# Moving the query-key product of a gated DeltaNet stage from the second step to the last level of the triangular inversion

## Chip, cores and metric

The kernel runs on one core of one Trainium2 chip. The metric is the device time of one execution in microseconds (us). The core has a matrix engine (PE, TensorE), a vector engine (DVE, VectorE), an activation engine (ACT, ScalarE), GpSimd (POOL) and a queue engine (SP) that issues the transfers. PE writes into eight banks of PSUM, called `bank[0]` to `bank[7]` here. DVE and ACT read the banks and write to SBUF.

## What is computed

The reference is one step of a hybrid layer on 640 tokens (512 latent, 128 of the prompt): an input projection, a bidirectional gated DeltaNet branch, a Hyena branch by FFT, gates and output projection, then a mixture of 16 experts. The change touches the DeltaNet branch, whose core is this (four heads, two scan directions):

```python
def chunk_gated_delta(q, k, v, g, beta, s0):
    gc = jnp.cumsum(g, -1)
    decay = jnp.exp(jnp.where(incl, gc[..., :, None] - gc[..., None, :], -jnp.inf))
    kb = k * beta[..., None]
    lower = jnp.where(strict, jnp.einsum('bhncd,bhnsd->bhncs', kb, k) * decay, 0.0)
    rhs = jnp.concatenate([v * beta[..., None], kb * jnp.exp(gc)[..., None]], -1)
    sol = lax.linalg.triangular_solve(eye + lower, rhs, left_side=True, lower=True, unit_diagonal=True)
    u, w = sol[..., :dv], sol[..., dv:]
    a_intra = jnp.einsum('bhncd,bhnsd->bhncs', q, k) * decay
    def step(s, xs):
        qi, ki, ui, wi, gi, ai = xs
        v_new = ui - jnp.einsum('bhck,bhkv->bhcv', wi, s)
        o = (jnp.einsum('bhck,bhkv->bhcv', qi * jnp.exp(gi)[..., None], s)
             + jnp.einsum('bhcs,bhsv->bhcv', ai, v_new))
```

`a_intra`, the product of queries and keys times the decay, is what is moved. It is needed only for the output `o`, after the triangular system is solved.

## The kernel before

The program is written engine by engine, each with its own list of instructions and waits on counting semaphores; nothing reorders them but what the code says. The DeltaNet stage walks over five positions (`p` = 0 to 4), each a tile of 128 tokens. At each position both scan directions are worked on in turn (`r` = 0 forward, `r` = 1 backward), each with four banks of its own, `bank[4 * r + b]`, `b` = 0 to 3.

At a position PE first transposes the matrix L (step LN, line 465). Then the inverse of the triangular matrix is built up by doubling over levels 1 to 6 (`LEVELS` = 7). A level is a relay between three engines: PE makes the product W (step `W{lev}`, bank 0), ACT copies it to `dW` (line 1125), PE multiplies it both ways (steps `MM{lev}` and `MU{lev}`, banks 1 and 2), and DVE blends the results into `dMh` and `dUh` by masks (line 1585, steps `PM{lev}` and `P{lev}`). The two directions alternate, so that one's copies lie beside the other's products. Level 6, the last, has no MM and works on half of the partitions; DVE copies the result into `dU` (line 1645, step U). Then follow WT, V (both need the inverse), VN (DVE, line 1649), the outputs OS, and the first products of the next position (R and KK).

At level 1 of each position, DVE also still has the outputs of the position before to finish (`outputs(p - 1, r)`, lines 1564, 1567 and 1576: the output tile and the new state). PE's first MM of each direction waits for them (`dn_o{r}`). The query-key product QK stands at level 1 on PE, behind W of each direction, in bank 3; DVE multiplies it with the decay into `dAT` (line 1634). The key transposes KT (line 475) use the same bank at level 3.

All products of the stage are recorded at line 534, the helper that issues a matmul; a float32 product leaves two records, so QK of one direction (four heads) is `x8` and W of one direction (four heads, two halves) is `x16`. In the names of the records, `front` is the region of most work tiles, `misc` holds `dW`, `hbuf` in this stage holds keys and queries, `dec` the decays, `ck` constants.

Step names are turned into semaphore values by the tables `PES`, `ACTS` and `DVE` at the end of the file.

Of the kernel before, what the change touches and what calls it, by code (L numbers as in the profile page):

```python
# [29 lines left out]
ALU = mybir.AluOpType  # L30
# [3 lines left out]
P = 128  # L34
# [7 lines left out]
E = 16  # L42
# [130 lines left out]
def build(nc, T, O):  # L173

    ctx = ExitStack()
    with ctx:
# [248 lines left out]
        def delta_pe(pe, mm):  # L425
# [30 lines left out]
            for p in range(NT):  # L456
# [9 lines left out]
                for lev in range(1, LEVELS - 1):  # L466
                    for r in range(2):
                        dve(r, f"PM{lev - 1}")
                        in_halves(r, 0, 0, lambda hh, half, o: mm(o, dLnT[r][half, hh, half], dMh[r][half, hh, :])).then_inc(sem(f"dn_pe{r}"), 1)
                        if lev == 1:  # L470
                            act(r, "EG")
                            heads(r, 3, lambda hh, o: mm(o, tile(p, r, kT, hh), tile(p, r, qT, hh))).then_inc(sem(f"dn_pe{r}"), 1)
                        if lev == KT_LEVEL:
                            dve(r, "AT")
                            heads(r, 3, lambda hh, o: pe.transpose(o, tile(p, r, kT, hh), ident)).then_inc(sem(f"dn_pe{r}"), 1)  # L475
                    for r in range(2):
                        if lev == 1 and p:
                            pe.wait_ge(sem(f"dn_o{r}"), 5 * p)
                        act(r, f"W{lev}")
                        dve(r, f"P{lev - 1}")  # L480
                        in_halves(r, 1, 0, lambda hh, half, o: mm(o, dUh[r][half, hh, :], dW[r][half, hh, :])).then_inc(sem(f"dn_pe{r}"), 1)
                        in_halves(r, 2, 0, lambda hh, half, o: mm(o, dW[r][half, hh, :], dUh[r][half, hh, :])).then_inc(sem(f"dn_pe{r}"), 1)
                for r in range(2):
                    dve(r, f"PM{LEVELS - 2}")
                for hh in range(HEADS):
                    for r in range(2):
                        a, z = halves[r], halves[1 - r]
                        i = mm(bank[4 * r][z, HB * hh:HB * hh + HB], dLnT[r][a, hh, z], dMh[r][a, hh, :])
                        if hh == HEADS - 1:
                            i.then_inc(sem(f"dn_pe{r}"), 1)  # L490
                for r in range(2):
                    act(r, f"W{LEVELS - 1}")
                    dve(r, f"P{LEVELS - 2}")
# [37 lines left out]
        def _(pe):  # L531
# [348 lines left out]
            pe.wait_ge(sem("list_T"), 1)  # L880
            mm(bank[5][0:E, 0:P], list_T[:, E:2 * E], C("flip"))
            mm(bank[5][0:E, P:2 * P], list_T[:, 2 * E:3 * E], ident).then_inc(sem("list_back"), 1)
# [373 lines left out]
        def _(dve):  # L1256
# [352 lines left out]
            for p in range(NT):  # L1609
# [13 lines left out]
                for lev in range(1, LEVELS - 1):  # L1623
# [6 lines left out]
                    for r in range(2):  # L1630
                        t = TILE[r][p]
                        if lev == 1:
                            pe_(r, "QK")
                            ds[r].add(V.tensor_tensor(dAT[r], bank4(r, 3), dD[r], ALU.mult))
# [11 lines left out]
                for r in range(2):  # L1646
                    pe_(r, "V")
                    for hh in range(HEADS):
                        ds[r].add(V.tensor_scalar(dVN[r][:, hh, :], bank[4 * r][:, P * hh:P * hh + P],
                                                  d_beta[:, x(p, r, hh):x(p, r, hh) + 1], None, ALU.mult))  # L1650
# [136 lines left out]
            V.tensor_copy(list_T, bank[7][:, 0:3 * E]).then_inc(sem("list_T"), 1)  # L1787
            dve.wait_ge(sem("list_back"), 1)
# [84 lines left out]
def steps(*named):  # L1873
    out, n = {}, 0
    for name, k in named:
# [9 lines left out]
                               ((f"W{lev}", 1), *((("QK", 1),) if lev == 1 else ()), *((("KT", 1),) if lev == KT_LEVEL else ()),  # L1885
# [3 lines left out]
                   ((f"PM{lev}", 1), (f"P{lev}", 1), *((("AT", 1),) if lev == 1 else ()), *((("QG", 1),) if lev == 2 else ()))],  # L1889
                   ("DIAG", 2), ("U", 1), ("VN", 4))  # L1890
# [60 lines left out]
```

## Time and profile before

| | |
|---|---|
| time, median of 3 runs | 1506.91 us (1506.87 to 1507.93) |
| the profiled execution, own time | 1507.03 us |
| its span in the profile | 1505.0 us |
| PE busy, share of the span | 93% |
| DVE busy | 32% |
| ACT busy | 16% |
| PE clock granted, mean | 0.972 of full |

The profiled execution took 2.0 us more than its span, and lies 0.1 us above the median. In the trace, times are counted from the span's start. The clock granted is given as a share of full speed: 1.00 is 2.4 GHz and 0.50 is 1.2 GHz. "Busy" for PE ends with the modelled end of the last matmul, so two groups of records can overlap by about 0.2 us.

### The profile page before, as it was taken

Reading aid. Unit: us, or ns where it says so; the run is one execution under the profiler, and the core shown is the slowest. Engines: PE = TensorE matmul, PEld = TensorE weight load, DVE = VectorE, ACT = ScalarE, POOL = GpSimd, SP = SyncE. Lnnn points to the kernel's source line nnn. Section 1 sums busy time; section 2 is a strip of 40 time slices with the busy share of each in tenths; the row PEclk is TensorE's granted clock in tenths of the full one; section 3 lists DMA queues with packets and bytes.
Section 4 is the critical chain, followed back from the end, with each engine's and each line's share of the span. In section 5 each row is a group of like instructions: output and inputs, shape, how many; then the busy total and the mean of one; then the engine's idle time right before and its main releaser. Section 6 shows DMA issues by size and latency. Waiting matters only on the chain.

```text
span 1505.0 us, 24373 instructions
## 1 busy us (share of the span) xinstructions
PE 1395.9 (93%) x10824; PEld 759.9 (50%) x10824; DVE 481.9 (32%) x1097; ACT 247.5 (16%) x479; POOL 71.3 (5%) x63
## 2 busy tenths in 40 slices
PE   5799999998999999999999994999999999999991
PEld 1355554656888885555555442444444444334440
DVE  5223226736666661102102674111111111111115
ACT  3311113224233332100010022000010000000100
POOL 0000000000000000000000001111111111111110
PEclk9999999999999999999999996999999999999996
DMA  9911313402000000433022137799999999999984
GB/s 366 344 63 63 120 57 143 142 26 71 2 2 2 2 16 0 168 112 126 0 70 89 65 142 295 284 385 392 393 392 393 393 385 383 392 392 392 393 334 150
DMA packets 91914, 298.91 MB, mean 199 GB/s; under 512 B 3419, under 2 KB 7515, under 8 KB 91212
## 3 DMA queue, kind: packets, MB, share of 16 engines
q1 hardware_dynamic: 80764, 270.93, 46.8%
q0 software_dynamic: 7680, 17.11, 4.5%
q10 hardware_dynamic: 3408, 9.96, 1.7%
q8 instruction: 49, 0.80, 0.2%
q14 instruction: 13, 0.11, 0.0%
HBM read 280.69 MB, written 17.30 MB: 198 GB/s over the span
## 4 chain that ended last, share of the span: by engine, by line
PE 54%; DMA 11%; DVE 4%; issue 1%; ACT 0%; SPq 0%; POOL 0%; DVEq 0%; POOLq 0%
PE bank L534 52%; DMA ring<-w_e_up_dram 10%; DVE hbuf L1731 1%; PE bank L896 0%; DVE front L1585 0%; DVE hbuf L1868 0%; DVE stats L1866 0%; PE bank L931 0%; DMA front<-u_dram,misc 0%; DVE misc L1782 0%; DMA y_dram<-front,misc 0%; DMA hbuf<-y_dram 0%; PE bank L475 0%; DVE misc L1780 0%; DVE front L1783 0%
## 5 line engine op out<-in xcount | busy, mean ns | idle before, releaser
L534 PE MATMUL bank<-front,ring 128*128 128x512 f32 (+1 forms) x1736 | 488.2, 441 | 1.7 <-DVE front L1297 0.9
L534 PE MATMUL bank<-ring,front 128*32 128x256 f32 (+3 forms) x3312 | 429.3, 459 | 5.5 <-DMA ring<-w_e_up_dram 3.3
L534 PEld LDWEIGHTS bank<-front,ring 128*128 128x128 f32 (+1 forms) x1736 | 264.7, 190 | 229.2 <-issue 226.7
L534 PEld LDWEIGHTS bank<-ring,front 128*32 128x32 f32 (+3 forms) x3312 | 178.5, 124 | 254.3 <-issue 205.2
L534 PE MATMUL bank<-front 128*32 128x256 f32 (+3 forms) x2976 | 275.7, 353 | 4.4 <-DVE front L1645 2.4
L534 PEld LDWEIGHTS bank<-front 128*32 128x32 f32 (+3 forms) x2976 | 167.0, 140 | 107.1 <-issue 81.5
L1848 DVE TENSOR_TENSOR front<-bank,front 128x512 f32<-128x512 f32 x16 | 11.1, 692 | 280.5 <-PE bank L534 280.5
L1374 DVE SCALAR_TENSOR_TENSOR front<-bank,pk,front 128x511 f32<-128x511 f32 x64 | 32.2, 545 | 99.2 <-ACT front L1015 98.6
L1585 DVE COPY_PREDICATED front<-ck,bank 128x256 f32<-128x256 uint32 (+1 forms) x120 | 52.8, 444 | 23.9 <-PE bank L534 21.5
L1207 ACT ACTIVATE front<-bank 128x512 f32<-128x512 f32 x16 | 9.6, 597 | 274.2 <-PE bank L534 274.2
L1697 DVE TENSOR_TENSOR front<-bank,front 128x512 f32<-128x512 f32 x8 | 5.5, 692 | 127.0 <-PE bank L534 127.0
L1248 POOL DMA_INDIRECT y_dram<-front,misc x16 | 24.9, 1557 | 441.3 <-DVE front L1857 441.3
L1225 POOL DMA_DIRECT2D u_dram<-front x5 | 3.0, 599 | 895.8 <-DVE front L1714 895.8
L534 PE MATMUL bank<-front,misc 64*64 64x64 f32 (+1 forms) x912 | 40.4, 239 | 5.2 <-ACT misc L1125 5.2
L1148 ACT ACTIVATE front<-bank 128x512 f32<-128x512 f32 x20 | 11.9, 597 | 185.8 <-PE bank L534 185.7
L1211 ACT ACTIVATE front<-bank 128x512 f32<-128x512 f32 x16 | 9.6, 597 | 177.1 <-PE bank L931 177.1
L1857 DVE SCALAR_TENSOR_TENSOR front<-bank,misc 128x512 f32<-128x512 f32 x16 | 12.0, 751 | 78.6 <-PE bank L534 78.6
L1125 ACT ACTIVATE misc<-bank 128x256 f32<-128x256 f32 (+1 forms) x60 | 22.9, 382 | 77.2 <-PE bank L534 75.2
L534 PEld LDWEIGHTS bank<-front,misc 64*64 64x64 f32 (+1 forms) x912 | 31.4, 135 | 8.1 <-ACT misc L1125 5.7
L534 PE MATMUL bank<-misc,front 64*64 64x64 f32 x800 | 33.1, 222 | 2.5 <-DVE front L1576 2.0
L1374 DVE SCALAR_TENSOR_TENSOR hbuf<-bank,pk,hbuf 128x511 f32<-128x511 f32 (+1 forms) x32 | 16.1, 546 | 55.5 <-ACT hbuf L1015 55.2
L1014 ACT ACTIVATE front<-bank,pk 128x512 f32<-128x512 f32 x16 | 12.1, 755 | 123.6 <-PE bank L534 123.6
(271 smaller groups left out, 900.0 us busy)
## 6 DMA issues: line engine op xcount, KB each, us to landing
ring<-w_e_gate_dram SPq DMA_DIRECT2D x32, 2048.0 KB, 18.5
ring<-w_e_up_dram SPq DMA_DIRECT2D x32, 2048.0 KB, 20.1
front<-w_e_down_dram SPq DMA_DIRECT2D x32, 2048.0 KB, 19.6
ring<-w_in_dram SPq DMA_DIRECT2D x11, 2048.0 KB, 7.9
ring<-w_mod_dram SPq DMA_DIRECT2D x10, 2048.0 KB, 12.8
front<-w_mod_dram SPq DMA_DIRECT2D x2, 2048.0 KB, 19.5
ring<-w_out_dram SPq DMA_DIRECT2D x2, 2048.0 KB, 7.8
h_spill<-hbuf ACTq DMA_DIRECT2D x1, 2560.0 KB, 8.7
```

The source lines that it names most:

```text
L534: return pe.matmul(out, lhsT, rhs, start=(k == 0), stop=(k == n - 1))
L1014: A(d[:, 0:SEQ_S], bank[n % 2][:, :], ACT.Identity, bias=bias, scale=w).then_inc(sem("tap"), 1)
L1125: A(dW[r][z, :, :], bank[4 * r][z, 0:HB * HEADS].rearrange("p (h c) -> p h c", h=HEADS), ACT.Copy) \
L1148: A(dst[:, 0:SEQ_S], bank[n % 2][:, :], f).then_inc(sem("zg"), 1)
L1207: A(sil, bank[0][:, :], ACT.Silu).then_inc(sem("sil"), 1)
L1211: A(hdT.rearrange("p (h j) s -> p h j s", h=2), by_block(6, 0, 64, 4), ACT.Copy).then_inc(sem("hidT"), 1)
L1248: pool.indirect_dma_start(y_halves, bass.IndirectOffsetOnAxis(ap=add_row[:, 0, e:e + 1], axis=0), ys, None, compute_op=ALU.add).then_inc(s ...
L1374: cs_.add(V.scalar_tensor_tensor(out, bank[b][:, o[0] - shift:o[1] - shift], w[:, tap_:tap_ + 1], out, ALU.mult, ALU.add))
L1585: return V.copy_predicated((dMh, dUh)[which][r][part, :, :], m, data)
L1731: out.add(V.scalar_tensor_tensor(h[:, t, :], h[:, t, :], mv[:, t, 0:1], rows[:, 0, :], ALU.subtract, ALU.mult))
L1848: V.tensor_tensor(hd, bank[1][:, :], sil, ALU.mult).then_inc(sem("hid_e"), 1)
L1857: V.scalar_tensor_tensor(ys, bank[7][:, :], aff[:, 0, bass.ds(e, 1)], g2s, ALU.mult, ALU.mult).then_inc(sem("ys"), 1)
```

## The change

QK of both directions is taken out of level 1 and put on PE between the W products of level 6 and their MU products, into bank 1 (free by then) in place of bank 3. DVE's product into `dAT` moves from level 1 to behind the two copies into `dU` at the end of level 6, and DVE waits for its own earlier work (`settle`) before VN. The key transposes at level 3 no longer wait for `dAT`, but for ACT's reading of bank 3 (step EG). Apart from this stage, two semaphores of the expert routing (`list_T`, `list_back`) are folded into two others (`top_list`, `list_tr`) at a second value; order and number of the waits there stay the same.

```diff
@@ -467,11 +467,8 @@
                     for r in range(2):
                         dve(r, f"PM{lev - 1}")
                         in_halves(r, 0, 0, lambda hh, half, o: mm(o, dLnT[r][half, hh, half], dMh[r][half, hh, :])).then_inc(sem(f"dn_pe{r}"), 1)
-                        if lev == 1:
+                        if lev == KT_LEVEL:
                             act(r, "EG")
-                            heads(r, 3, lambda hh, o: mm(o, tile(p, r, kT, hh), tile(p, r, qT, hh))).then_inc(sem(f"dn_pe{r}"), 1)
-                        if lev == KT_LEVEL:
-                            dve(r, "AT")
                             heads(r, 3, lambda hh, o: pe.transpose(o, tile(p, r, kT, hh), ident)).then_inc(sem(f"dn_pe{r}"), 1)
                     for r in range(2):
                         if lev == 1 and p:
@@ -488,6 +485,8 @@
                         i = mm(bank[4 * r][z, HB * hh:HB * hh + HB], dLnT[r][a, hh, z], dMh[r][a, hh, :])
                         if hh == HEADS - 1:
                             i.then_inc(sem(f"dn_pe{r}"), 1)
+                for r in range(2):
+                    heads(r, 1, lambda hh, o: mm(o, tile(p, r, kT, hh), tile(p, r, qT, hh))).then_inc(sem(f"dn_pe{r}"), 1)
                 for r in range(2):
                     act(r, f"W{LEVELS - 1}")
                     dve(r, f"P{LEVELS - 2}")
@@ -877,9 +876,9 @@
             pe.transpose(bank[6][0:2 * E, P:2 * P], halved[:, 3 * E:5 * E], ident).then_inc(sem("prob_tr"), 1)
             pe.wait_ge(sem("top_list"), 1)
             pe.transpose(bank[7][:, 0:3 * E], top_list, ident[0:3 * E, 0:3 * E]).then_inc(sem("list_tr"), 1)
-            pe.wait_ge(sem("list_T"), 1)
+            pe.wait_ge(sem("top_list"), 2)
             mm(bank[5][0:E, 0:P], list_T[:, E:2 * E], C("flip"))
-            mm(bank[5][0:E, P:2 * P], list_T[:, 2 * E:3 * E], ident).then_inc(sem("list_back"), 1)
+            mm(bank[5][0:E, P:2 * P], list_T[:, 2 * E:3 * E], ident).then_inc(sem("list_tr"), 1)
             pe.wait_ge(sem("token_row"), 1)
             pe.transpose(bank[7][0:CAP, 0:E], top_token, ident[0:E, 0:E]).then_inc(sem("token_tr"), 1)
             pe.wait_ge(sem("lane_row"), 1)
@@ -1629,9 +1628,6 @@
                         ds[r].add(blend(r, lev, 1, slice(0, P), in_bank(r, 2)))
                     for r in range(2):
                         t = TILE[r][p]
-                        if lev == 1:
-                            pe_(r, "QK")
-                            ds[r].add(V.tensor_tensor(dAT[r], bank4(r, 3), dD[r], ALU.mult))
                         if lev == 2:
                             dve.wait_ge(sem(f"dn_act{r}"), ACT_N * p + ACTS["EG"])
                             ds[r].add(V.tensor_tensor(dQG[r], qT[:, :, P * t:P * t + P], dQG[r], ALU.mult))
@@ -1644,7 +1640,11 @@
                     a, z = halves[r], halves[1 - r]
                     ds[r].add(V.tensor_copy(dU[r][a, :, z], in_bank(r, 2)[a]))
                 for r in range(2):
+                    pe_(r, "QK")
+                    ds[r].add(V.tensor_tensor(dAT[r], bank4(r, 1), dD[r], ALU.mult))
+                for r in range(2):
                     pe_(r, "V")
+                    ds[r].settle()
                     for hh in range(HEADS):
                         ds[r].add(V.tensor_scalar(dVN[r][:, hh, :], bank[4 * r][:, P * hh:P * hh + P],
                                                   d_beta[:, x(p, r, hh):x(p, r, hh) + 1], None, ALU.mult))
@@ -1784,8 +1784,8 @@
                 s.settle()
             V.tensor_copy(top_list[:, CAP_S:2 * CAP_S], top_index).then_inc(sem("top_list"), 1)
             dve.wait_ge(sem("list_tr"), 1)
-            V.tensor_copy(list_T, bank[7][:, 0:3 * E]).then_inc(sem("list_T"), 1)
-            dve.wait_ge(sem("list_back"), 1)
+            V.tensor_copy(list_T, bank[7][:, 0:3 * E]).then_inc(sem("top_list"), 1)
+            dve.wait_ge(sem("list_tr"), 2)
             value, token = top_list[0:E, 0:CAP_S], top_list[0:E, CAP_S:2 * CAP_S]
             value_2, token_2 = bank[5][0:E, 0:CAP_S], bank[5][0:E, CAP_S:2 * CAP_S]
             step = lane_aff[:, 1, 0:CAP_S]
@@ -1882,12 +1882,12 @@
 BLOCK_ORDER = (0, 4, 5, 6, 7, 1, 2, 3)
 KT_LEVEL = 3
 PES, PE_N = steps(("LN", 1), *[s for lev in range(1, LEVELS) for s in
-                               ((f"W{lev}", 1), *((("QK", 1),) if lev == 1 else ()), *((("KT", 1),) if lev == KT_LEVEL else ()),
+                               ((f"W{lev}", 1), *((("QK", 1),) if lev == LEVELS - 1 else ()), *((("KT", 1),) if lev == KT_LEVEL else ()),
                                 *(((f"MM{lev}", 1),) if lev < LEVELS - 1 else ()), (f"MU{lev}", 1))], ("WT", 1), ("V", 1), ("OS", 1))
 ACTS, ACT_N = steps(("EG", 1), *[(f"W{lev}", 1) for lev in range(1, LEVELS)], ("WT", 1))
 DVE, DVE_N = steps(("ZERO", 1), ("MU", 1), ("P0", 4), ("PM0", 0), *[v for lev in range(1, LEVELS - 1) for v in
-                   ((f"PM{lev}", 1), (f"P{lev}", 1), *((("AT", 1),) if lev == 1 else ()), *((("QG", 1),) if lev == 2 else ()))],
-                   ("DIAG", 2), ("U", 1), ("VN", 4))
+                   ((f"PM{lev}", 1), (f"P{lev}", 1), *((("QG", 1),) if lev == 2 else ()))],
+                   ("DIAG", 2), ("U", 1), ("AT", 1), ("VN", 4))
 DVE_N -= DVE["ZERO"]
 TILE = ((0, 1, 2, 3, 4), (3, 2, 1, 0, 4))
 MOD_TRANSPOSE = {3: 4, 7: 5, 11: 6, 15: 7, 19: 8}
```

The next rows are PE's at the start of the second position, p = 1. `misc,front` and `front,misc` with 64x64 are the MM and MU products, `hbuf,front` with 128x128 is QK, and the other 64x64 rows are W.

```order
L465 MATMUL bank<-ck,front 128x128 [waits dn_LT1]
L465 MATMUL bank<-ck,front 128x128 x3
L534 MATMUL bank<-front 64x64 [waits dn_dve0]
L534 MATMUL bank<-front 64x64 x7
L534 MATMUL bank<-hbuf,front 128x128 [waits dn_act0]
L534 MATMUL bank<-hbuf,front 128x128 x3
L534 MATMUL bank<-front 64x64 [waits dn_dve1]
L534 MATMUL bank<-front 64x64 x7
L534 MATMUL bank<-hbuf,front 128x128 [waits dn_act1]
L534 MATMUL bank<-hbuf,front 128x128 x3
L534 MATMUL bank<-misc,front 64x64 [waits dn_dve0,dn_act0,dn_o0]
```

In the changed kernel (whose lines are numbered one lower here) the same place reads as follows.

```order
L465 MATMUL bank<-ck,front 128x128 [waits dn_LT1]
L465 MATMUL bank<-ck,front 128x128 x3
L533 MATMUL bank<-front 64x64 [waits dn_dve0]
L533 MATMUL bank<-front 64x64 x7
L533 MATMUL bank<-front 64x64 [waits dn_dve1]
L533 MATMUL bank<-front 64x64 x7
L533 MATMUL bank<-misc,front 64x64 [waits dn_dve0,dn_act0,dn_o0]
```

The four products of each direction are gone from between the waits on DVE.

PE's rows around level 6 of the second position of the kernel before are these; 64x64 with both `dn_dve` is W, the next is MU, and the 128x128 rows are WT.

```order
L534 MATMUL bank<-front 64x64 [waits dn_dve1,dn_dve0]
L534 MATMUL bank<-front 64x64 x7
L534 MATMUL bank<-front,misc 64x64 [waits dn_act1,dn_dve1,dn_dve0,dn_act0]
L534 MATMUL bank<-front,misc 64x64 x7
L534 MATMUL bank<-front 128x128 [waits dn_kgd0,dn_dve0]
```

In the changed kernel they are these.

```order
L533 MATMUL bank<-front 64x64 [waits dn_dve1,dn_dve0]
L533 MATMUL bank<-front 64x64 x7
L533 MATMUL bank<-hbuf,front 128x128 x8
L533 MATMUL bank<-front,misc 64x64 [waits dn_act1,dn_dve1,dn_dve0,dn_act0]
L533 MATMUL bank<-front,misc 64x64 x7
L533 MATMUL bank<-front 128x128 [waits dn_kgd0,dn_dve0]
```

The eight products, with no wait of their own, now stand ahead of MU's wait on ACT.

DVE's rows at the end of level 6 of the same position in the changed kernel are these; L1641 writes `dU` and L1644 is the moved multiplication into `dAT`, ahead of VN at L1649.

```order
L1641 COPY front<-bank 64x4x64 [waits dn_pe0]
L1641 COPY front<-bank 64x4x64 [waits dn_pe1]
L1644 TENSOR_TENSOR front<-bank,front 128x512 [waits dn_pe0]
L1644 TENSOR_TENSOR front<-bank,front 128x512 [waits dn_pe1]
L1649 TENSOR_SCALAR front<-bank,dec 128x128 [waits dn_dve0,dn_pe0]
```

In the kernel before, the two multiplications stood between the blends of level 1 and those of level 2.

## Rows read from the trace of the kernel before

**Rows 1.** The page: span, and the busy time of the matrix engine.
```profile
span 1505.0 us, 24373 instructions
PE 1395.9 (93%) x10824; PEld 759.9 (50%) x10824; DVE 481.9 (32%) x1097; ACT 247.5 (16%) x479; POOL 71.3 (5%) x63
```

**Rows 2.** Two stretches behind the stage: busy time by engine, clock, DMA share, GB/s.
```profile
560.00:890.00 330.00, 330.00 (x1183) 176.01 (x1182) 82.66 (x163) 29.54 (x62) 2.46 (x4) 1.00 0.21 77
933.00:1480.00 547.00, 536.13 (x4832) 221.45 (x4832) 73.73 (x177) 45.76 (x64) 64.48 (x48) 0.99 0.98 368
```

**Rows 3.** The chain that ended last, third position: start, us, what.
```profile
449.52 0.35 DVE front L1576
...
467.46 16.20 PE bank L534 x128
```

**Rows 4.** Timeline of PE, level 1, second position: start, us, line, tiles, [idle before].
```profile
404.48 0.68 PE L534 MATMUL bank<-front 64*64 64x64 f32 x16 [0.17 <-DVE front L1585]
405.09 1.16 PE L534 MATMUL bank<-hbuf,front 128*128 128x128 f32 x8
406.38 0.68 PE L534 MATMUL bank<-front 64*64 64x64 f32 x16
406.99 1.16 PE L534 MATMUL bank<-hbuf,front 128*128 128x128 f32 x8
408.25 0.68 PE L534 MATMUL bank<-misc,front 64*64 64x64 f32 x16
...
410.07 0.68 PE L534 MATMUL bank<-misc,front 64*64 64x64 f32 x16 [0.66 <-DVE front L1576]
```

**Rows 5.** Timeline of DVE, the same stretch.
```profile
405.41 0.92 DVE L1585 COPY_PREDICATED front<-ck,bank 64x256 f32<-64x256 uint32 x2
...
407.08 1.12 DVE L1576 SCALAR_TENSOR_TENSOR front<-front,dec,bank 128x128 f32<-128x128 f32 x4
...
408.90 1.11 DVE L1576 SCALAR_TENSOR_TENSOR front<-front,dec,bank 128x128 f32<-128x128 f32 x4
...
411.60 1.28 DVE L1634 TENSOR_TENSOR front<-bank,front 128x512 f32<-128x512 f32 x2
```

**Rows 6.** Timeline of PE, level 6 and behind it, second position.
```profile
424.74 0.68 PE L534 MATMUL bank<-front 64*64 64x64 f32 x16 [0.17 <-DVE front L1585]
426.46 0.68 PE L534 MATMUL bank<-front,misc 64*64 64x64 f32 x16 [1.03 <-ACT misc L1125]
427.61 3.90 PE L534 MATMUL bank<-front 128*128 128x128 f32 x32 [0.47 <-DVE front L1645]
...
432.24 1.95 PE L534 MATMUL bank<-front 128*128 128x128 f32 x16
434.02 1.06 PE L534 MATMUL bank<-ck,dec 128*128 128x128 f32 x8
```

**Rows 7.** Timeline of DVE, level 6 and VN, second position.
```profile
427.14 0.87 DVE L1645 COPY front<-bank 64x256 f32<-64x256 f32 x2 [0.94 <-PE bank L534]
431.55 1.13 DVE L1649 TENSOR_SCALAR front<-bank,dec 128x128 f32<-128x128 f32 x4 [3.53 <-PE bank L534]
```

**Rows 8.** Stretches behind two level 6 waits, and at level 1 (columns as rows 2).
```profile
426.00:430.00 4.00, 3.07 (x36) 2.96 (x37) 1.04 (x3) 1.10 (x3) 0.00 (x0) 1.00 0.00 0
468.00:472.00 4.00, 4.00 (x24) 4.00 (x23) 0.00 (x0) 1.19 (x2) 0.00 (x0) 0.57 0.02 4
...
402.00:410.00 8.00, 6.15 (x92) 5.02 (x90) 7.22 (x21) 0.87 (x3) 0.00 (x0) 1.00 0.01 2
```

**Rows 9.** Timelines of DVE and of PE, level 1, first position.
```profile
364.10 0.91 DVE L1585 COPY_PREDICATED front<-ck,bank 64x256 f32<-64x256 uint32 x2
...
364.46 1.70 PE L534 MATMUL bank<-hbuf,front 128*128 128x128 f32 x8
366.09 0.68 PE L534 MATMUL bank<-front 64*64 64x64 f32 x16
...
367.79 0.68 PE L534 MATMUL bank<-misc,front 64*64 64x64 f32 x16
```

## Prediction

> **What bounds the kernel now.** I read the page first: PE is busy 93% of a span of 1505.0 us [rows 1]. Next, whether a microsecond gained or lost in the delta stage reaches the end. Behind the stage PE has no gap at all from 560 to 890 us, at full clock, and from 933 to 1480 us the transfers are busy 98% of the time [rows 2]. The loads of that last stretch go into buffers that PE's earlier products free, so both stretches should start earlier or later with the end of the delta stage, one for one. Then the chain of what ended last: inside the stage it runs over PE, but at level 1 over DVE's state update (line 1576), and through level 6 into a long PE piece [rows 3]. The timelines of PE and DVE at these two places decide the case, and the granted clock in short stretches around them.
>
> **Level 1: what is taken out.** QK takes PE 405.09 to 406.38 and 406.99 to 408.25, some 2.55 us of each position [rows 4]. That looks like a gain of five times 2.5 us, but the rows of DVE say otherwise. W of the second direction may start when DVE's blend ends at 405.41 + 0.92 = 406.33, and it starts at 406.38. The first MM waits for the state update that ends at 407.08 + 1.12 = 408.20, and it starts at 408.25. The second MM waits for 408.90 + 1.11 = 410.01, and starts at 410.07, after an idle time of its own [rows 4, 5]. DVE works here without a gap, on work that the change leaves alone. So three starts in a row are already DVE's, QK only fills the time between them, and without it PE stands idle: about 1.2 us twice (405.1 to 406.4 and 407.0 to 408.25, less the tail of W) beside the 0.66 us there is. Price at the second, third and fourth position: 0. The fifth has smaller updates, and I give it 0 too; it could be 0.3 us better.
>
> The first position has no outputs before it. There DVE's blend ends at 364.10 + 0.91 = 365.01, while W of the second direction starts only at 366.09 behind QK, and the first MM at 367.79 [rows 9]. Without QK, W can start at 365.05 and MM 0.61 us later (404.48 to 405.09 in rows 4), plus about 0.2 us because the clock is low there (the first direction's QK took 1.70 us [rows 9] in place of the 1.16 us of rows 4): 365.9. **Term 1: -1.9 us, once.**
>
> DVE's multiplication into dAT (1.28 us for both directions, at 411.60 [rows 5]) leaves level 1. PE runs without a wait from 410.07 to the end of level 5 in that position, so nobody waits for DVE there: 0. The lower bound is a gain of a few tenths. The key transposes lose a wait that was long over: 0.
>
> **Level 6: what is put in.** W starts at 424.74, MU at 426.46 after 1.03 us idle for ACT [rows 6]. QK goes between. The 16 records of two directions take 434.02 - 432.24 = 1.78 us, by an equal group of 128x128 products [rows 6]; W itself hands over after 0.61 us. So MU starts at 424.74 + 0.61 + 1.78 = 427.13, some hundredths more for its own wait: 0.7 us later than before, of 1.78 us of work. Bounds: 0.4 us, if the products go at the shorter 1.16 us for eight of rows 4 with their tails overlapping; 1.5 us if they go at 1.29 us (405.09 to 406.38), a step in which I have just read a wait. **Term 2: 5 x 0.7 = +3.5 us.** The copies into dU and WT move with it.
>
> DVE's multiplication now follows the copies into dU. They end 0.87 us after their start, and DVE is then idle 3.53 us before VN [rows 7]. 1.28 us fit in, and VN moves with V, which PE sets. Cost 0. Without this cover it would be 1.3 us a position. The routing's renamed semaphores cost 0: the same waits on the same work, some tens of nanoseconds in doubt.
>
> **The clock.** At the third position the granted clock is 0.57 over the 4 us that follow level 6, while in the second it is 1.00 [rows 8]. The first and fourth read 0.57 like the third, the fifth 1.00 like the second, so three falls in five. Each costs 4 x 0.43 = 1.7 us, since PE is busy throughout. What stands ahead of each fall is the same: W, 1.03 us idle, MU, 0.47 us idle. The clock falls after sparse stretches, though not at each, and where the low stretch begins isn't fixed to the code. With QK between W and MU only waits of 0.17 and about 0.5 us are left, so I expect no fall. **Term 3: 3 x -1.7 = -5.1 us.**
>
> Level 1 becomes what level 6 was. Today its 8 us are at full clock with PE busy 6.15 us [rows 8]; without QK's 2.5 us it is 3.7 us, in pieces, with waits of 1.2, 1.2 and 0.7 us, sparser and longer than level 6. So I expect a fall at each of the second to fifth positions. The price isn't 1.7 us, because PE has slack here until 410.07. A fall that begins near 406 is spent between the waits and costs nothing; one that begins near 408 slows the second direction's MM and MU, 0.6 us; one near 410 lies wholly in dense work, 1.7 us. I take 0.5 us as the middle, since the sparse time starts at 404 and an early fall is as likely as a late one. **Term 4: 4 x 0.5 = +2.0 us**, bounds 0 and 4 x 1.7 = 6.8 us.
>
> The Trainium skill, "TensorE: Matmul & The Clock Gate", in the section "HAM oscillation — how this bites in real kernels", has the clock fall when bursts are parted by idle time as long as a DMA wait of several microseconds. By that alone no wait here would lower it, and term 4 would be 0. This trace disagrees: clock 0.57 behind waits of 1.03 and 0.47 us [rows 6, 8]. The page's next section ("A second HAM failure mode: psum-queue depth-cycling") tells of short idles between groups that make the clock swing, which speaks against this change; it would leave term 4 as it stands.
>
> **Sum.** -1.9 + 3.5 - 5.1 + 2.0 = -1.5 us against the profiled execution's own time of 1507.03, so 1505.5. The median of the runs is 0.1 us lower: 1505.4 us. What a measurement of this kernel can tell from no change is about 0.2%, 3.0 us. I forecast no change that can be told, as four terms of a few microseconds that nearly cancel.
>
> **The rivals.**
> A, the forecast: falls move from level 6 to level 1 and cost less there. 1505.4 us, own range 1503.5 to 1507.5. Chance 0.50.
> B, no falls at level 1, with the level 6 falls gone as well: term 4 is 0, sum -3.5, 1503.4 us. For it: the fifth position shows the same waits of level 6 without a fall. Against: the new idle time is twice that of level 6. Chance 0.18. (The first of the two rules of the Trainium skill's page named above would have it so.)
> C, falls at level 1 that last into the dense products behind 410.07, at each position: term 4 is 6.8, sum +3.3, 1510.2 us, slower. It is slower by over 0.2% from 1.65 us a fall, (3.0 + 3.5) / 4. For it: PE is dense from 410.07, and a fall lasts as long as the whole of level 1's second half. Against: all four would have to begin near 410. Chance 0.08.
> D, level 6 keeps its falls although the wait for ACT is filled: term 3 is 0, sum +3.6, 1510.5 us. For it: the wait of 0.47 us for dU stays. Against: PE would be busier there than in the second position, which kept 1.00. Chance 0.08.
> E, QK is really on the path at level 1, by PE's records, in which it ends at 408.15, a tenth ahead of MM. Four positions then give 2.5 us each, and with terms 1 to 3: -1.9 + 3.5 - 5.1 - 10.0 = -13.5, 1493.4 us. Against: DVE's ends come 0.05 us ahead of each of the three starts. Chance 0.04.
> The rest, 0.12, is for mixtures, such as a different count of falls, or other falls further on, which may begin and end elsewhere when all is shifted.
>
> **Numbers.** Faster by over 0.2% means below 1503.9: most of B, the lower edge of A, E: 0.27. Slower by over 0.2%, above 1509.9: half of C and of D and some of the rest: 0.10. Within: 0.63. Range: 1502.2 to 1509.3, which holds A and B and cuts off E and most of C and D.
>
> **What the changed profile would show.** PE's timeline at level 1 of the second position: two idle times of about 1.2 us in front of the second W and the first MM, put down to DVE, and the level as long as before (404.48 to 410.07 is 5.6 us). In the first position it is 1.9 us shorter. At level 6, W to MU takes 2.4 in place of 1.72 us, with no idle time. DVE's multiplication lies in what was 3.53 us idle. The granted clock is 1.00 behind every level 6 and near 0.5 somewhere in level 1 of the second to fifth positions. The prediction is wrong if the level 1 clock stays at 1.00 (B), if PE is dense and at half clock behind 410.07 (C), if the clock still falls behind level 6 (D), or if the level 1 starts move forward (E).

## The result: slower by 0.33%, and the profile after

Over 20 runs each, the changed kernel takes 1513.8 us in the median (1510.15 to 1518.37) and the kernel before 1508.12 us (1505.64 to 1512.06). The ratio is 1.0033 with a 95% interval of 1.0023 to 1.0042, so slower, by about 5 us. The changed kernel's times lie in two groups of ten, 1510.15 to 1512.57 and 1515.04 to 1518.37 us, and its median in the gap between them; the means are 5.0 us apart and the lowest times 4.5. A second series on one chip (12 runs of the changed kernel, 35 of the kernel before) gives 1.003, 1.0015 to 1.0046. The forecast was 1505.4 us, not different from before: wrong.

The page of the changed kernel's profiled execution (own time 1515.99 us) answers to [rows 1]:

```profile
span 1514.0 us, 24383 instructions
PE 1404.2 (93%) x10824; PEld 768.8 (51%) x10824; DVE 482.5 (32%) x1097; ACT 247.9 (16%) x479; POOL 71.4 (5%) x63
```

The span is 9.0 us longer than before. To see where, take two landmarks of the chain that ended last. In the kernel before they are the start of one piece soon after the stage and of one at the routing (start, us, what):

```profile
580.71 0.44 PE bank L596 x4
...
890.35 0.70 DVE front L1719
```

In the changed kernel they are:

```profile
589.50 0.44 PE bank L595 x4
...
899.15 0.70 DVE front L1719
```

Both are later by 8.8 us, so nothing is gained or lost between them, and 0.2 us behind them. All else lies ahead of 590 us. There it splits in two. PE's first transposes of the stage start at 364.46 in place of 360.19 us: 4.3 us are lost **ahead** of the stage, in code that is the same. The other 4.5 us are lost **in** the stage. The expert loop behind did keep step, as the prediction said it would.

The level 1 of the second position on PE, to be held against [rows 4], is this (start, us, tiles, idle before):

```profile
408.23 0.68 PE L533 MATMUL bank<-front 64*64 64x64 f32 x16 [0.17 <-DVE front L1584]
410.12 0.68 PE L533 MATMUL bank<-front 64*64 64x64 f32 x16 [1.20 <-DVE front L1584]
412.00 1.12 PE L533 MATMUL bank<-misc,front 64*64 64x64 f32 x16 [1.20 <-DVE front L1575]
412.91 1.06 PE L533 MATMUL bank<-front,misc 64*64 64x64 f32 x16
413.81 1.12 PE L533 MATMUL bank<-misc,front 64*64 64x64 f32 x16
414.72 0.95 PE L533 MATMUL bank<-front,misc 64*64 64x64 f32 x16
415.51 1.10 PE L533 MATMUL bank<-front 64*64 64x64 f32 x32
```

The two waits of 1.20 us, put down to DVE's blend and to its state update, stand where the query-key products stood. The first MM starts 3.77 us behind W, as before (404.48 to 408.25). The kernel before goes on, behind the first MM of [rows 4], with these two groups, the first direction's MU and the next level (the second direction's MM and MU lie between them):

```profile
408.77 0.63 PE L534 MATMUL bank<-front,misc 64*64 64x64 f32 x16
...
411.05 1.10 PE L534 MATMUL bank<-front 64*64 64x64 f32 x32
```

What is new in the changed kernel is the length of the MM and MU groups, 1.12 and 1.06 us in place of 0.68 and 0.63, at half clock (0.57 over the 4 us from 412, below). The second direction's MM still starts 5.58 us behind W (before 5.59), but no longer behind an idle time: PE is busy with the first direction until then. The next level starts 7.28 us behind W, 0.71 us later than before (404.48 to 411.05).

Level 6 of the same position on PE, to be held against [rows 6]:

```profile
429.20 0.68 PE L533 MATMUL bank<-front 64*64 64x64 f32 x16 [0.17 <-DVE front L1584]
429.81 2.05 PE L533 MATMUL bank<-hbuf,front 128*128 128x128 f32 x16
431.80 0.68 PE L533 MATMUL bank<-front,misc 64*64 64x64 f32 x16
432.98 3.90 PE L533 MATMUL bank<-front 128*128 128x128 f32 x32 [0.50 <-DVE front L1641]
```

W to MU takes 2.60 us, before 1.72; W to WT 3.78, before 2.87. The moved products cost 0.9 us a position.

DVE, at level 6 of the first position (compare [rows 7]):

```profile
391.03 0.87 DVE L1641 COPY front<-bank 64x256 f32<-64x256 f32 x2 [1.85 <-PE bank L533]
391.94 1.29 DVE L1644 TENSOR_TENSOR front<-bank,front 128x512 f32<-128x512 f32 x2
395.44 1.13 DVE L1649 TENSOR_SCALAR front<-bank,dec 128x128 f32<-128x128 f32 x4 [2.21 <-PE bank L533]
```

The multiplication into dAT lies inside what was idle time, and 2.21 us of it are left.

Stretches of the changed kernel (columns as in rows 2: busy time by engine, granted clock, DMA share, GB/s): behind level 6 of the third and fourth positions, then at level 1 of the second, fourth and fifth positions, then ahead of the stage.

```profile
473.00:477.00 4.00, 3.50 (x42) 3.32 (x41) 2.13 (x4) 1.19 (x2) 0.00 (x0) 1.00 0.02 4
515.00:519.00 4.00, 3.50 (x42) 3.24 (x41) 2.13 (x4) 0.93 (x2) 0.00 (x0) 1.00 0.02 4
...
412.00:416.00 4.00, 4.00 (x82) 3.97 (x84) 3.15 (x9) 0.00 (x0) 0.00 (x0) 0.57 0.02 4
...
494.00:500.00 6.00, 5.41 (x100) 5.38 (x102) 3.85 (x12) 0.38 (x1) 0.00 (x0) 0.50 0.00 0
535.00:541.00 6.00, 5.59 (x100) 5.40 (x102) 4.26 (x9) 0.38 (x1) 0.00 (x0) 0.50 0.01 3
343.50:360.50 17.00, 15.88 (x60) 12.55 (x59) 5.76 (x23) 6.92 (x13) 0.00 (x0) 0.51 0.13 40
```

No fall of the clock is left behind level 6 (1.00 in the first two rows; [rows 8] had 0.57 for the third position). By the trace's record of the granted clock all of the second to fifth positions have one at level 1, and in the fourth and fifth the clock stays at 1.2 GHz for 6.8 us, deep into dense work. The last row is the loss ahead of the stage: 17 us at 1.2 GHz.

The whole positions, from one transpose of the backward direction to the next, show the price. First the kernel before (second, third and fourth position):

```profile
403.65:443.51 39.86, 36.22 (x672) 33.85 (x672) 27.16 (x75) 12.36 (x34) 0.00 (x0) 1.00 0.01 2
443.51:484.94 41.43, 37.79 (x673) 35.42 (x673) 27.16 (x75) 12.36 (x34) 0.00 (x0) 0.96 0.01 2
484.94:526.23 41.29, 37.76 (x672) 35.42 (x672) 27.06 (x75) 12.36 (x34) 0.00 (x0) 0.96 0.01 3
```

Then the changed kernel:

```profile
407.41:448.88 41.47, 37.33 (x672) 35.24 (x672) 27.30 (x75) 12.39 (x34) 0.00 (x0) 0.96 0.01 2
448.88:490.13 41.25, 37.10 (x672) 35.01 (x673) 27.30 (x75) 12.39 (x34) 0.00 (x0) 0.96 0.01 2
490.13:532.48 42.35, 38.36 (x672) 36.40 (x672) 27.18 (x75) 12.39 (x34) 0.00 (x0) 0.92 0.01 3
```

A position at full clock took 39.86 us, or 41.4 with a fall behind level 6. Now it is 39.86 + 0.9 = 40.8 plus 0.5 to 1.7 us for a fall at level 1.

### The profile page after: what moved, and what is told of

It is laid out like the page before. It is cut to its first block, busy times and chain, and to the rows that moved or that the text cites. A ratio compares the mean times of both kernels' runs of the same rounds, so it can differ in the third digit from the quotient of the medians.

```text
span 1514.0 us, 24383 instructions
## 1 busy us (share of the span) xinstructions
PE 1404.2 (93%) x10824; PEld 768.8 (51%) x10824; DVE 482.5 (32%) x1097; ACT 247.9 (16%) x479; POOL 71.4 (5%) x63
## 4 chain that ended last, share of the span: by engine, by line
PE 49%; DMA 11%; DVE 3%; issue 0%; SPq 0%; POOL 0%; ACT 0%; POOLq 0%; DVEq 0%
PE bank L533 48%; DMA ring<-w_e_up_dram 10%; DVE hbuf L1731 1%; PE bank L895 0%; DVE hbuf L1868 0%; DVE stats L1866 0%; PE bank L930 0%; DMA front<-u_dram,misc 0%; DVE misc L1782 0%; DMA y_dram<-front,misc 0%; DVE misc L1780 0%; DMA hbuf<-y_dram 0%; DVE front L1783 0%; SPq L393 0%; PE bank L935 0%
## 5 line engine op out<-in xcount | busy, mean ns | idle before, releaser
L533 PE MATMUL bank<-front,misc 64*64 64x64 f32 (+1 forms) x912 | 43.8, 251 | 0.0
L533 PE MATMUL bank<-misc,front 64*64 64x64 f32 x800 | 37.6, 242 | 3.9 <-DVE front L1575 3.5
L533 PEld LDWEIGHTS bank<-front,misc 64*64 64x64 f32 (+1 forms) x912 | 35.2, 149 | 3.0 <-issue 2.4
L533 PEld LDWEIGHTS bank<-misc,front 64*64 64x64 f32 x800 | 31.8, 153 | 7.2 <-DVE front L1575 3.9
```

Of the source, the lines that this page charges most:

```text
L533: return pe.matmul(out, lhsT, rhs, start=(k == 0), stop=(k == n - 1))
```

## The experiments

The theory: the products at level 1 cost nothing, but kept PE busy in waits that belong to DVE, and without them the clock falls there. Rivals: the loss lies in the fall ahead of the stage (rival 1), or in the length of the moved products alone (rival 2). The changed kernel again, level 1 filled, one direction at each place and level 6 filled ran on one chip beside the kernel before, the other four on another chip, again beside the kernel before. A ratio is to the kernel before on the same chip, with its 95% interval.

**The changed kernel again.** No edit.

> The changed kernel once more, unaltered, for a second trace and a comparison on one chip. Theory (the clock): inside the delta stage each position repeats what the first trace of the changed kernel shows, 40.8 us plus 0.5 to 1.6 us for a clock fall at level 1, and 3 to 5 us above the kernel before in all. Rival 1 (the fall ahead of the stage): the 4.3 us that the first trace lost between 343 and 364 us, in code that is the same in both kernels, are not of the change and come or go from run to run; then this trace may reach the stage at about 360 us, and the times fall into groups some 4 us apart. Rival 2 (the length of the products alone): the stage is slower by 0.9 us a position and nothing else.

1512.18 us (1509.95 to 1518.83), ratio 1.003 (1.0015 to 1.0046). In its trace (own time 1511.53 us) the stage starts at 360.61 us, so the 17 us fall isn't there, while the positions repeat the first trace to 0.04 us, and each level 1 has its fall:

```profile
403.52:444.96 41.44, 37.28 (x672) 35.19 (x673) 27.28 (x75) 12.36 (x34) 0.00 (x0) 0.96 0.01 2
444.96:486.19 41.23, 37.08 (x673) 34.99 (x673) 27.28 (x75) 12.36 (x34) 0.00 (x0) 0.96 0.01 2
486.19:528.54 42.35, 38.34 (x673) 36.38 (x673) 27.18 (x75) 12.36 (x34) 0.00 (x0) 0.92 0.01 3
```

So the two losses come apart. The one ahead of the stage comes and goes; the one in the stage stays. Equal mean clocks (0.969) stand beside 1510.89 and 1514.01 us in these runs, so something besides the clock moves single times by a few microseconds; what, isn't known.

**Level 1 filled again.** The products stay at level 6 and are issued at level 1 too, unread:

```diff
+                        if lev == 1:
+                            act(r, "EG")
+                            heads(r, 3, lambda hh, o: mm(o, tile(p, r, kT, hh), tile(p, r, qT, hh)))
                         if lev == KT_LEVEL:
                             act(r, "EG")
```

> The changed kernel with the query-key products of both directions issued at level 1 as well, as in the kernel before, into bank 3 where nobody reads them: work is added, none of it waited for. Theory (the clock): with the waits of 1.2 us filled again the granted clock stays at 1.00 through level 1 and behind level 6 of the second to fifth positions, each position takes 39.9 + 0.9 = 40.8 us, and the kernel is 2 to 4 us faster than the changed one although it does more. Rival 2 (the length of the products alone): the time is that of the changed kernel or up to 2 us more, for the first position, where the products are not hidden.

1511.08 us (1507.11 to 1513.83), ratio 1.0011 (0.9997 to 1.0025). The medians of the two kernels are 1.1 us apart, and the means 2.8 us, over 12 runs each that spread over 6.7 and 8.9 us, so they say little; the traces say it sharply. The one of this kernel has own time 1507.82, against 1511.53 for the changed kernel without the fall ahead of the stage, and its clock is full in every position from the second on:

```profile
403.86:444.63 40.77, 38.13 (x689) 35.69 (x689) 27.29 (x75) 12.39 (x34) 0.00 (x0) 1.00 0.01 2
444.63:485.39 40.76, 38.12 (x688) 35.68 (x688) 27.27 (x75) 12.39 (x34) 0.00 (x0) 1.00 0.01 2
485.39:526.03 40.64, 38.11 (x688) 35.68 (x688) 27.17 (x75) 12.39 (x34) 0.00 (x0) 1.00 0.01 2
```

PE has sixteen more records a position and finishes it 0.5 to 1.7 us sooner. From the first transposes of the stage to the landmark at 590 us (581.42 us here) it takes 220.90 us, the changed kernel 225.04 and 224.94, the kernel before 220.52. This confirms the theory for the falls, and rival 2 fails as a whole cause; its 0.9 us is the part that remains.

**Half of that filling.** Two of four products of each direction at level 1, unread.

```diff
+                        if lev == 1:
+                            act(r, "EG")
+                            for hh in range(2):
+                                mm(bank[4 * r + 3][:, P * hh:P * hh + P], tile(p, r, kT, hh), tile(p, r, qT, hh))
```

> The changed kernel with two of the four products of each direction issued at level 1 as well, unread: the waits of 1.2 us are half filled, 0.6 us each. Theory (the clock): between the changed kernel (falls in all of the second to fifth positions, two of them of double length) and the one with all four (none): fewer or shorter falls at level 1, and a time between the two. Rival (the order of the instructions, or the waits themselves, not how full PE is): falls as in the changed kernel.

1509.86 us (1505.06 to 1512.5), ratio 1.0007 (0.9995 to 1.0019); own time of the trace 1505.43. I had expected something between; it is as good as the full filling:

```profile
402.86:443.63 40.77, 37.23 (x680) 34.79 (x681) 27.28 (x75) 12.36 (x34) 0.00 (x0) 1.00 0.01 2
443.63:484.39 40.76, 37.24 (x680) 34.79 (x681) 27.29 (x75) 12.36 (x34) 0.00 (x0) 1.00 0.01 2
```

The fourth and fifth positions have no fall either. So the rival (the order of the instructions or the waits themselves) fails: the waits are still there, 0.56 and 0.57 us long in the second position, with PE's work between them.

**No query-key product.** The changed kernel with the product left out and nothing put at level 6.

```diff
-                for r in range(2):
-                    heads(r, 1, lambda hh, o: mm(o, tile(p, r, kT, hh), tile(p, r, qT, hh))).then_inc(sem(f"dn_pe{r}"), 1)
...
-                    pe_(r, "QK")
+                    pe_(r, f"MU{LEVELS - 1}")
```

> The changed kernel without the query-key products at all: the multiplication into dAT reads whatever bank 1 holds, so the intra-chunk part of the outputs is left out of the computation. This is the removal at level 1 alone, with nothing put in at level 6. Theory (the clock): MU of level 6 starts 1.7 us behind W again, so a position would take 39.9 us at full clock, but both sparse places are open: falls at level 1 or behind level 6 in every position, 1.5 us a position on average or more, so that the kernel with less work for PE is no faster than the kernel before, 1507 to 1511 us. Rival 2 (the length of the products alone): faster than before by the first position's 1.9 us at least, and by 4.5 us or more than the changed kernel.

1507.12 us (1505.32 to 1514.56), ratio 1.0004 (0.999 to 1.0018). With less work for PE it is no faster than the kernel before; rival 2 asked for at least 1.9 us, and the interval allows 1.5. It is also 5 us below the median of the changed kernel (taken on the other chip), and that is what rival 2 asked, so the trace has to decide. MU of level 6 starts 1.71 us behind W again, which makes 39.9 us a position at full clock. Removal by itself costs 1.4 and 1.3 us in the second and third positions, with the clock at 0.92:

```profile
402.48:443.74 41.26, 36.16 (x656) 34.25 (x656) 27.28 (x75) 12.36 (x34) 0.00 (x0) 0.92 0.01 2
443.74:484.87 41.13, 36.28 (x657) 34.36 (x657) 27.30 (x75) 12.36 (x34) 0.00 (x0) 0.92 0.01 2
```

In this trace the falls of the second to fifth positions lie at level 1, and only the first position has one behind level 6. The fourth position costs 1.3 us (40.99 over 39.74), the fifth 0.5 us, so the average of the four is 1.1 us, below the 1.5 that I had expected.

**One direction at each place.** The forward direction's product at level 6, the backward one's at level 1. Its multiplication on DVE is counted on a semaphore of its own.

```diff
-                for r in range(2):
-                    heads(r, 1, lambda hh, o: mm(o, tile(p, r, kT, hh), tile(p, r, qT, hh))).then_inc(sem(f"dn_pe{r}"), 1)
+                        if lev == 1 and r == 1:
+                            act(r, "EG")
+                            heads(r, 3, lambda hh, o: mm(o, tile(p, r, kT, hh), tile(p, r, qT, hh))).then_inc(sem("dn_qk1"), 1)
...
+                for r in range(2):
+                    if r == 0:
+                        heads(r, 1, lambda hh, o: mm(o, tile(p, r, kT, hh), tile(p, r, qT, hh))).then_inc(sem(f"dn_pe{r}"), 1)
```

> The changed kernel with only the forward direction's query-key product (and its multiplication on DVE) at level 6; the backward direction's stands at level 1 as in the kernel before. Theory (the clock): level 6 costs nothing (the product of about 1.0 us lies in the wait of 1.03 us) and its falls are gone; level 1 keeps one wait of 1.2 us and one of 0.66 us and may have a fall at some positions. Positions of 39.9 to 40.6 us, time 1 to 4 us below the kernel before and 5 to 7 us below the changed one. Rival 2 (the length of the products alone): the time of the kernel before within 1 us.

1509.9 us (1505.0 to 1514.53), ratio 1.0007 (0.9992 to 1.0021). My forecast of 1 to 4 us below the kernel before missed: by time rival 2's guess (that of before) is the nearer one. In the trace the stage does what the theory says: level 6 is free, and one level 1 of four has a fall.

```profile
407.28:447.15 39.87, 36.16 (x673) 33.84 (x673) 27.26 (x75) 12.39 (x34) 0.00 (x0) 1.00 0.01 2
...
487.02:527.34 40.32, 37.40 (x672) 35.12 (x672) 27.34 (x75) 12.38 (x34) 0.00 (x0) 0.96 0.01 3
```

This trace has the 17 us fall ahead of the stage as well, so it reaches the stage at 364.09 us. How often that fall comes with each kernel isn't known, and a gain of 1 to 2 us drowns in it. Nine of this kernel's twelve runs have a mean clock of 0.967 or 0.968, as the traced one (0.967), so it may well be in most of them.

**The kernel before with level 6 filled.** Four unread products in the wait of 1.03 us, nothing else changed.

```diff
+                r = 0
+                heads(r, 1, lambda hh, o: mm(o, tile(p, r, kT, hh), tile(p, r, qT, hh)))
                 for r in range(2):
                     act(r, f"W{LEVELS - 1}")
                     dve(r, f"P{LEVELS - 2}")
```

> The kernel before, with the query-key product of the forward direction issued a second time (four products, eight records) between W and MU of level 6 into bank 1, where nobody reads it: it fills PE's wait of 1.03 us for ACT. Theory (the clock): MU of level 6 starts at most 0.1 us later, the falls behind level 6 are gone, each position takes 39.9 to 40.0 us, and the kernel is faster than the kernel before by the falls it has on average, 1.7 us each, 1 to 5 us. Rival: the falls stay or come elsewhere, and the time is that of before or up to 0.5 us more.

1505.69 us (1501.56 to 1509.68), ratio 0.9979 (0.9965 to 0.9992): faster than both kernels. PE in the second position, and the second and third positions whole:

```profile
424.76 0.68 PE L536 MATMUL bank<-front 64*64 64x64 f32 x16 [0.17 <-DVE front L1587]
425.38 1.16 PE L536 MATMUL bank<-hbuf,front 128*128 128x128 f32 x8
426.48 0.68 PE L536 MATMUL bank<-front,misc 64*64 64x64 f32 x16
...
403.67:443.55 39.88, 37.25 (x680) 34.81 (x680) 27.18 (x75) 12.38 (x34) 0.00 (x0) 1.00 0.01 2
443.55:483.42 39.87, 37.26 (x681) 34.81 (x681) 27.17 (x75) 12.39 (x34) 0.00 (x0) 1.00 0.01 2
```

MU starts 1.72 us behind W, as before, and no fall is left behind any level 6. Taken together, the seven traces with level 6 filled (two of the changed kernel, two with its level 1 filled or half filled, the one with a direction at each place, this one and the next) have none behind any of their 35 levels 6; the two of the kernel before have six in ten.

**The start of the stage filled too.** On top of that, 16 unread products once, around the first position's transposes.

```diff
+            pe.wait_ge(sem("dn_E1"), 4)
+            for _ in range(3):
+                heads(1, 1, lambda hh, o: mm(o, tile(0, 1, kT, hh), tile(0, 1, kT, hh)))
...
+                    if p == 0 and r == 0:
+                        heads(1, 1, lambda hh, o: mm(o, tile(0, 1, kT, hh), tile(0, 1, kT, hh)))
```

> The kernel before with the four filling products at level 6, and in addition, once, twelve unread products ahead of the first position's transposes and four between them, in PE's waits of 2.7 and 1.5 us. Theory (the clock): the falls at 351 to 370 us around the first position go or shorten, and the first position's 41.3 us become 38 to 40 us, so 1 to 3 us faster than with the level 6 filling alone; the fall of 17 us that some runs have from 343 us on begins ahead of it, but may end sooner. Rival: these falls hang on the stretch from 340 to 352 us, which is not filled, and nothing changes.

1503.3 us (1498.92 to 1508.25), ratio 0.9969 (0.9955 to 0.9983), the fastest of all. PE there:

```profile
360.94 2.94 PE L541 MATMUL bank<-front 128*128 128x128 f32 x24 [0.33 <-DVE front L1552]
363.72 0.60 PE L468 MATMUL bank<-ck,front 128*128 128x128 f32 x4
...
365.52 0.66 PE L468 MATMUL bank<-ck,front 128*128 128x128 f32 x4 [0.31 <-DVE front L1560]
```

The groups have their full-clock lengths, and the first position (365.52 to the same transpose of the second, 404.34) takes 38.8 us in place of 41.3. The gain over the kernel with level 6 filled alone is 2.4 us by medians whose intervals overlap; the trace's 2.5 us in the first position is the firmer number. The traced execution itself, 1504.90 us, is no faster than that of the other (1504.35): it starts at 39.54 us what the other starts at 36.99, far ahead of anything that was altered.

**The kernel before again.** No edit.

> The kernel before once more, as a second trace of it and as a measure of what the comparison makes of no change. Theory (the clock): its falls behind level 6 do not come at the same positions in each execution; none at level 1; ratio 1.000 within 0.15%.

1509.35 us (1507.11 to 1514.74), ratio 1.0007 (0.9996 to 1.0018): what the comparison makes of no change. Its trace happens to be of the slowest of its runs, own time 1514.74, and has the fall ahead of the stage as the changed kernel's first trace had:

```profile
345.50:362.50 17.00, 15.88 (x59) 12.62 (x59) 5.70 (x22) 6.92 (x13) 0.00 (x0) 0.51 0.12 38
```

So rival 1 is right about the traces, which overstated the change (9.0 us against 5 in the means), and wrong about the change. The falls behind level 6 are three again, now in the first, second and fourth positions.

**All traces and runs together.** The second column is from the first transposes of the stage to the landmark soon behind it (580.71 us in the kernel before, 589.50 in the changed one, and the same piece in the others). The third counts the falls of the second to fifth positions in the trace's record of the granted clock. The last one needs no trace: every run has its mean granted clock on record.

| kernel | stage, us | falls | mean clock of all runs (lowest to highest) |
|---|---|---|---|
| before, two traces | 220.52, 221.37 | level 6: 2, 2 | 0.972 (0.966 to 0.975), 81 runs |
| changed, two traces | 225.04, 224.94 | level 1: 4, 4 | 0.967 (0.962 to 0.970), 32 runs |
| changed, level 1 filled | 220.90 | none | 0.973 (0.970 to 0.976), 12 runs |
| changed, level 1 half filled | 220.97 | none | 0.974 (0.971 to 0.977), 12 runs |
| changed, no query-key product | 221.40 | level 1: 4 | 0.966 (0.961 to 0.968), 12 runs |
| one direction at each place | 217.90 | level 1: 1 | 0.969 (0.967 to 0.974), 12 runs |
| before, level 6 filled | 217.46 | none | 0.975 (0.971 to 0.978), 12 runs |
| the same, start filled too | 214.61 | none | 0.976 (0.972 to 0.978), 12 runs |

The two kernels that leave level 1 empty have the lowest clock over all their runs, and filling it brings the clock back over all runs, not in the traced one alone. But the two traces of the changed kernel (0.963 and 0.965) are not typical of it: 17 of its 32 runs have 0.969 or 0.970, so less of their time at 1.2 GHz than either trace. Where they lack it isn't known, and that each of its level 1 stretches has a fall is shown for the two traces only. The stage loses 3.6 to 4.5 us by the traces, depending on the trace of the kernel before, and the means are 5.0 us apart. Whether the rest comes from a 17 us fall that is more frequent in the changed kernel stays open.

## Why the prediction was wrong, step by step

**That the stage reaches the end one for one** was right: 8.8 us at 590 us, 9.0 at the end.

**Level 1 belongs to DVE, taking QK out gives nothing there** was right. The first MM starts 3.77 us behind W in both kernels, and the waits are 1.20 us each. Rival E is dead.

**Term 1 (first position, -1.9 us) failed.** Beside the kernel before, the first position gains nothing: it took 41.3 us (362.37 to 403.65), of which a fall behind level 6 was some 1.6, so with 0.9 for the moved products it should take 40.6, and it takes 40.8 (366.64 to 407.41): +0.2 us. The first MM did start earlier, 2.57 us behind W in place of 4.38, near the gain that I had forecast, but at 1.2 GHz, as PE's rows of the changed kernel there show:

```profile
369.35 1.12 PE L533 MATMUL bank<-front 64*64 64x64 f32 x16 [0.54 <-DVE front L1584]
370.25 1.06 PE L533 MATMUL bank<-misc,front 64*64 64x64 f32 x16
...
373.67 1.46 PE L533 MATMUL bank<-front 64*64 64x64 f32 x32
```

From MM to the next level it is 3.42 us; before it was 1.92 us (367.79 to 369.71). I had reckoned with the low clock until QK's old place and no further. By the traces' record of the granted clock it was low until 365.6 us in the kernel before, and for 10.2 us from 364.2 in the changed one. That too is level 1's emptiness, in part: the changed kernel's second trace and the one with level 1 filled begin the stage and this low clock within 0.1 us of each other, and it lasts 10.2 us in the first (40.7 us for the position) and 6.8 in the second (41.2, with the products in it).

**Term 2 (level 6, +3.5 us) was too small:** 5 x 0.9 = 4.5 us. I took 1.78 us for sixteen records from a group of other operands; they take 1.99 us (429.81 to 431.80). That lies inside the bounds of 0.4 and 1.5 us. DVE's multiplication was hidden, as said.

**Term 3 (falls behind level 6 gone, -5.1 us) was right.** None is left in either trace of the changed kernel, and at 1.6 us each three were worth 4.7 us. Rival D is dead. The direct proof is the filling at level 6.

**Term 4 (falls at level 1, +2.0 us) was right in kind and mis-sized,** and it carries the largest part of the error, 2.5 of 6.0 us. Over 39.86, 39.86, 39.74 us (the fourth position without a fall, from the kernel with level 6 filled) and 0.9 us, the three positions shown cost 0.7, 0.5 and 1.7 us. The fifth costs 1.6 us: from its transpose to the landmark at 590 us it is 57.02 us (532.48 to 589.50), before 54.48 (526.23 to 580.71), less 0.9. Together 4.5 us in place of 2.0. The step that failed is the length. I took each fall to last as long as those behind level 6, 3.4 us, and so it does in the second and third positions. There the price by place was right: the fall begins with the first MM in the second position (412.00; I had 0.6 us for such a one, it cost 0.7) and 0.5 us ahead of it in the third (0.5 us). In the fourth and fifth positions it lasts 6.8 us, twice as long. It begins 0.7 us ahead of the first MM there and 0.3 us ahead of the second W, and so runs over 6 us into dense work, at 1.7 and 1.6 us. No fall began early in the sparse stretch, as I had thought as likely as a late one: in both traces they begin 3.8 to 4.6 us after the transposes, 2.4 in the fifth position. Why two of the four last longer stays open. This is rival C by half: it asked for 1.7 us at all four.

Put right, the sum is 0.2 + 4.5 - 4.7 + 4.5 = +4.5 us, where the forecast had -1.5 and the first traces of the two kernels show 4.5 in the stage. The means show 5.0, and the 4.3 us ahead of the stage in that trace were no part of the change. Two slips in my working changed nothing: QK's records fill 2 x 1.16 = 2.3 and not 2.5 us of level 1, and (3.0 + 3.5) / 4 is 1.63 and not 1.65.

**Of the Trainium skill's two sections** that the prediction weighed ("TensorE: Matmul & The Clock Gate"), "A second HAM failure mode: psum-queue depth-cycling" tells of short idles between groups of matmuls that make the clock swing between half and full. These traces agree, though the waits here are for DVE and not for a turn of PSUM banks: behind waits of 1.20 us the clock was 0.57 and 0.50 at level 1, and with half of each wait filled it was 1.00. The rule of "HAM oscillation — how this bites in real kernels", with idle times of several microseconds, taken alone isn't what these traces show.

## What to carry to other kernels

Work that hides in another engine's wait isn't free to move: here its second effect was to keep PE dense, and the clock at 2.4 GHz. Before moving it, add up PE's idle time at the place it leaves as well as the one it fills, and price a fall of the clock at the dense work that follows, not at the waits. Where a wait on PE can't be removed, a few unread products that fit inside it can pay: four of them a position gave 0.2% here (0.9979, 0.9965 to 0.9992). And take two traces of each kernel before trusting a difference of a few microseconds between them, and hold the mean clock of all runs beside the traced one's.

## What the runs showed of the hardware that I had not expected

- Filling half of each 1.2 us wait (0.5 us of products) kept the granted clock at 1.00 as well as filling all of it.
- A fall can go on through dense work: 0.50 over 6 us in which PE was busy 5.4 and 5.6 us, a good deal of it because it ran at half clock.
- By the trace's record of the granted clock, the changed kernel's two traces reach the stage 3.9 us apart and yet have their falls at the same offsets in each position, within 0.1 us. The two of the kernel before do not: one has them in the first, third and fourth positions, the other in the first, second and fourth.
- A stretch of unchanged code 17 us long, ahead of the stage, ran at 1.2 GHz in three of the ten traces (the changed kernel's first, the one with a direction at each place, the second of the kernel before) and not in the other seven. In those three the stage starts at 364.1 to 366.3 us, in the six others with that code unaltered at 359.4 to 360.6. What decides it from run to run stays open.
